# Encoder layer with grouped experts: the first expert tile's rows summed on chip by 0/1 columns, and expert 1's upper weight rows loaded after them

## The chip, the cores and the metric

One core of one Trainium2 chip runs the kernel. The metric is device time in microseconds of one execution; the median of three executions stands for the kernel, and less is better. PE is TensorE, DVE is VectorE, ACT is ScalarE, POOL is GpSimd and SP is SyncE, which issues most DMAs.

## The reference, cut to what matters

The layer has a token mixer (convolution branch and chunked attention) and then a mixture of experts on 1024 tokens of 1024 numbers. The change lies where the second begins. `x1` below is the first layer norm's output.

```python
def grouped_moe(h, w_router, b_router, w_gate_up, w_down):
    t = h.reshape(-1, d)                                   # 1024 x 1024
    logits = (t @ w_router + b_router).astype(jnp.float32) # 16 experts in 4 groups
    ...                                                    # best group, top 2 inside it
    for e in range(N_EXPERTS):
        g, u = jnp.split(t @ w_gate_up[e], 2, axis=-1)     # 1024 -> 2 x 512
        out = out + combine[:, e:e + 1] * ((jax.nn.silu(g) * u) @ w_down[e])
    return out.reshape(b, s, d)

x = layer_norm(ALPHA * x + mixed, ln1_g[l], ln1_b[l])
x = layer_norm(ALPHA * x + grouped_moe(x, ...), ln2_g[l], ln2_b[l])
```

All numbers are float32. Each token goes to two experts, and the kernel computes only those pairs.

## The kernel before, in words

**Tiles.** The 2048 pairs of token and expert are sorted by expert into tiles of 128 slots, every expert starting a tile of its own. Tile 0 is expert 0's first 128 pairs, and tile 1 belongs to expert 1 here. For each tile the kernel gathers 128 rows of `x1` from DRAM (`x1_dram`) into `xg`, transposes them on PE into `ps` banks 0 and 1 (`transpose_x`, L1626), splits the result into a high part (ACT, `x_t`, L1766) and a low part (DVE, `x_t`, L1932), multiplies by the gate and up weights (`up_rows`, L1634: for each of 8 weight rows 2 x 3 products of 512 columns), forms silu and product, transposes, and multiplies by the down weights. The result is added to `acc_dram` with a scatter.

**Weights.** `gu` has two places, each with 8 rows of 8 KB per partition, from 64 KB to 192 KB of the memory. Experts take turns. A place is loaded in four pairs of rows (`load_gu`, L1402, 1 MB each) by SP, which waits before each until the same pair of the expert before has landed, and, from expert 2 on, until PE is done with the rows that lay there. ACT writes the high part of a row (`gu_high`, L1452), DVE the low part (`gu_low`, L1458). Rows 4 to 7 of expert 1's place are 96 to 128 KB, which is where `x1` lies. The down weights (`dn_raw`, 2 MB) have one place, loaded by `load_dn` (L1411) when DVE has ended the low parts of the expert before.

**Order around the change.** Each engine's order is written out by hand. The last batch of router work is tokens 768 to 1023 (blocks 6 and 7). On PE (L1611 to L1624): last scores (`logits`), first positions (cumulative counts of expert 0's tokens), token ids of tile 0 (`first_ids`, the 0/1 columns `hot_0` times token numbers), positions of all experts, with idle products (`idle_products`, L1606: products nobody reads) between and behind. Then (L1688 to L1698):

```python
        transpose_x(0)
        slot_ids(0)
        pe.wait_ge(tx_lo, 1)
        pe.wait_ge(tot_set, 1)
        up_rows(0, set_1, range(1), 6)
        slot_ids(1)
        up_rows(0, set_1, range(1, KC // 2), 6)
        pe.wait_ge(tx_lo, 2)
        up_rows(0, set_1, range(KC // 2, KC - 1), 6)
        transpose_x(1)
        up_rows(0, set_1, range(KC - 1, KC), 6)
```

`slot_ids(c)` (L1677) waits for `hot_a[c]` and gives ids, slots and weights of all tiles. DVE (`vector_part`, L1938) computes the router's last batch, the hot columns of tile 0, the id of each slot of tile 0 (L1951), then slots: positions (L1962 to L1976), `hot_b` (L1980 to L1982), `hot_a[0]` (L1984), the low parts of tile 0's rows, `hot_a[1]`, then the tables by which every engine finds its expert, parity and end (until `tables` and `slots_ok`, L2011). POOL (`pool_part`, L1465) waits for all of `x1_dram`, gathers tile 0 by L1951's ids, later tile 1 by `ids_i` (L2003). ACT (`scalar_part`, L1759) splits expert 1's rows 0 to 5, then copies tile 0's high parts, then splits rows 6 and 7, then expert 0's four down rows (L1824), then tile 1's copy. SP (`sync_part`, L1414) waits for the stores of `x1`, loads expert 1's rows 4 to 7, expert 0's down weights, stores the column of sums (L1423), and waits for the tables before expert 2's loads.

## Time and profile before

| | us |
|---|---|
| median of 3 executions (lowest, highest) | 1136.28 (1134.98, 1137.42) |
| the profiled execution, its own time | 1138.08 |
| its span in the profile | 1136.3 |
| PE busy | 1101.5 (97%) |
| DVE busy | 803.9 (71%) |
| ACT busy | 529.4 (47%) |
| POOL busy | 234.3 (21%) |

The span is from the first to the last recorded instruction; the profiled execution's own time has 1.8 us around it. Instruction times are microseconds from the span's start. PE's busy time is modelled from pipelined products, so neighbouring records overlap in the timeline. A float32 product that is not a transpose shows as two records. A granted clock (PEclk) of 1.00 is 2.4 GHz, 0.50 is 1.2 GHz. The part of the span that concerns the change is from 690 (the last block of `x1`) to about 800 (tile 4).

### The profile page before, as it was taken

What the parts mean: (1) busy time and instruction counts of PE and PEld (TensorE: products, weight loads), DVE (VectorE), ACT (ScalarE), POOL (GpSimd) and SP (SyncE); (2) the same over time, 40 slices, a digit from 0 to 9 for tenths busy, and PEclk for the clock granted to TensorE, in tenths of its full rate; (3) what the DMA queues carried; (4) which work ended last, traced back from release to release, by engine and by line L of the source; (5) the groups of instructions that cost most, each with busy time, mean ns of one, the idle gap of its engine ahead of it and who ended that gap; (6) DMA issues with size and microseconds to landing.
All of it is one profiled execution on the core that took longest, in us unless ns stands there. A gap on an engine that the chain in (4) does not pass through costs nothing.

```text
span 1136.3 us, 16979 instructions
## 1 busy us (share of the span) xinstructions
PE 1101.5 (97%) x5563; PEld 915.1 (81%) x5564; DVE 803.9 (71%) x1154; ACT 529.4 (47%) x786; POOL 234.3 (21%) x190
## 2 busy tenths in 40 slices
PE   8999999999999999999999999999999999999984
PEld 7888888888978889878888887787888888888762
DVE  5799999935357765665685586798588556548767
ACT  5111112223456755645331124377578545548755
POOL 0000000000056864757000000124122111212220
PEclk9999999999999999999999998899999999999988
DMA  7121333233111010271731336589999876699966
GB/s 264 56 84 56 86 100 111 76 110 93 56 37 43 19 43 1 96 295 37 268 143 43 148 119 247 220 317 362 335 328 383 299 236 190 226 364 335 356 196 247
DMA packets 49797, 199.57 MB, mean 176 GB/s; under 512 B 7248, under 2 KB 7632, under 8 KB 47680
## 3 DMA queue, kind: packets, MB, share of 16 engines
q1 hardware_dynamic: 43536, 176.19, 41.7%
q0 software_dynamic: 6192, 22.49, 8.0%
q8 instruction: 40, 0.66, 0.2%
q14 instruction: 29, 0.24, 0.1%
HBM read 166.21 MB, written 32.52 MB: 175 GB/s over the span
## 4 chain that ended last, share of the span: by engine, by line
PE 84%; DMA 5%; DVE 4%; ACT 2%; POOL 2%; issue 2%; DVEq 0%; ACTq 0%; SPq 0%; POOLq 0%
PE ps L542 16%; PE ps L544 16%; PE ps L543 15%; PE ps L1562 9%; PE ps L1564 9%; PE ps L1563 8%; DMA gu<-in_wexp 3%; PE ps L642 2%; PE ps L628 2%; PE ps L614 2%; PE ps L1631 1%; PE ps L1558 1%; PE ps L1658 1%; POOL pr L497 1%; PE ps L1546 1%
## 5 line engine op out<-in xcount | busy, mean ns | idle before, releaser
L542 PE MATMUL ps<-xh,wh 128*128 128x512 f32 x512 | 203.3, 397 | 1.9 <-DVE xl L1028 1.6
L544 PE MATMUL ps<-xh,wl 128*128 128x512 f32 x512 | 199.5, 390 | 0.0
L543 PE MATMUL ps<-xl,wh 128*128 128x512 f32 x512 | 199.4, 390 | 0.0
L497 POOL TENSOR_SCALAR pr<-pr,rinv 128x640 f32<-128x640 f32 (+4 forms) x64 | 95.4, 1502 | 379.7 <-DVE rinv L1151 379.5
L1462 DVE TENSOR_TENSOR gu<-gu (+1 forms) x128 | 148.6, 1220 | 33.3 <-issue 22.9
L1050 DVE SCALAR_TENSOR_TENSOR cv<-u,dw_t,cv 128x1024 f32<-128x1024 f32 x120 | 154.1, 1284 | 3.7
L1562 PE MATMUL ps<-gu,xgh 128*128 x336 | 133.3, 397 | 3.2 <-DVE xgl L1936 2.2
L1456 ACT ACTIVATE gu<-gu (+1 forms) x128 | 124.3, 1050 | 25.8 <-DMA gu<-in_wexp 18.3
L1564 PE MATMUL ps<-gu,xgl 128*128 x336 | 131.2, 391 | 0.0
L1563 PE MATMUL ps<-gu,xgh 128*128 x336 | 130.8, 389 | 0.0
L542 PEld LDWEIGHTS ps<-xh,wh 128*128 128x128 f32 x512 | 96.1, 188 | 25.4 <-issue 6.3
L544 PEld LDWEIGHTS ps<-xh,wl 128*128 128x128 f32 x512 | 96.1, 188 | 20.3
L543 PEld LDWEIGHTS ps<-xl,wh 128*128 128x128 f32 x512 | 96.2, 188 | 19.3 <-issue 0.5
L861 ACT ACTIVATE wh<-raw 128x1024 fp32r<-128x1024 f32 x52 | 54.7, 1059 | 98.7 <-DMA raw<-in_wblk 98.4
L1023 DVE TENSOR_TENSOR wl<-raw,wh 128x1024 fp32r<-128x1024 f32 x40 | 50.3, 1259 | 47.3 <-ACT wh L861 47.1
L2028 DVE TENSOR_TENSOR dn_l<-dn_raw,dn_h 128x1024 fp32r<-128x1024 f32 x60 | 69.6, 1220 | 11.0 <-ACT dn_h L1779 10.1
L1562 PEld LDWEIGHTS ps<-gu,xgh 128*128 128x128 f32 x336 | 63.1, 188 | 16.9 <-issue 4.6
L1564 PEld LDWEIGHTS ps<-gu,xgl 128*128 128x128 f32 x336 | 63.0, 188 | 13.5
L1563 PEld LDWEIGHTS ps<-gu,xgh 128*128 128x128 f32 x336 | 63.2, 188 | 12.5
L1562 PE MATMUL ps<-dn_h,hbh 128*128 128x512 f32 x168 | 68.0, 405 | 1.6 <-DVE hbl L2032 1.5
L1564 PE MATMUL ps<-dn_h,hbl 128*128 128x512 f32 x168 | 66.3, 394 | 0.0
L1563 PE MATMUL ps<-dn_l,hbh 128*128 128x512 f32 x168 | 66.2, 394 | 0.0
(273 smaller groups left out, 2038.5 us busy)
## 6 DMA issues: line engine op xcount, KB each, us to landing
gu<-in_wexp SPq DMA_DIRECT2D x64, 1024.0 KB, 8.9
dn_raw<-in_wexp SPq DMA_DIRECT2D x16, 2048.0 KB
raw<-in_wblk SPq DMA_DIRECT2D x52, 512.0 KB, 4.2
gate_cols<-gst SPq DMA_DIRECT2D x16, 512.0 KB, 5.2
xf<-acc_rows SPq DMA_DIRECT2D x8, 512.5 KB, 8.0
xraw<-in_xT SPq DMA_DIRECT2D x8, 512.0 KB, 7.4
gcm<-gate_cols SPq DMA_DIRECT2D x8, 512.0 KB, 7.0
gam<-gate_cols SPq DMA_DIRECT2D x8, 512.0 KB, 15.2
```

Of the source, the lines that this page charges most:

```text
L497: pool.tensor_scalar(pr[n % 3][:, h, 0:nt * P], pr[n % 3][:, h, 0:nt * P], rinv[:, n % 3, h:h + 1], None, ALU.mult).then_inc(p_ready, 1)
L542: pe.matmul(o, a_h, b_h, start=first, stop=False)
L543: pe.matmul(o, a_h, b_l, start=False, stop=False)
L544: return pe.matmul(o, a_l, b_h, start=False, stop=last)
L861: act.activation(hi, src, ACT.Copy).then_inc(w_hi, 1)
L1050: dve.scalar_tensor_tensor(out=cv[:, j, :], in0=tap, scalar=w, in1=cv[:, j, :], op0=ALU.mult, op1=ALU.add).then_inc(conv_d, 1)
L1456: eng.activation(gu[:, par, k, 0, :], gu[:, par, k, 1, :].bitcast(F32), ACT.Copy).then_inc(gu_hi, 1)
L1462: eng.tensor_tensor(gu[:, par, k, 1, :], gu[:, par, k, 1, :].bitcast(F32), gu[:, par, k, 0, :], ALU.subtract).then_inc(gu_lo, 1)
L1562: pe.matmul(o, a_h, b_h, start=first, stop=False)
L1563: pe.matmul(o, a_h, b_l, start=False, stop=False)
L1564: return pe.matmul(o, a_l, b_h, start=False, stop=last)
L2028: dve.tensor_tensor(dn_l[:, k, :], dn_raw[:, k, :], dn_h[:, k, :], ALU.subtract).then_inc(dn_lo, 1)
```

## The change

Tile 0 is no longer gathered. Its transposed rows are the sum over the eight token blocks of `x1[:, t, chunk]` times the 0/1 columns `hot_0` of that block: 64 float32 products of 128 columns that add up in `ps` banks 0 and 1, where the transposes used to put them. Blocks 0 to 2 and 3 to 5 come before and after the positions, in place of idle products; blocks 6 and 7 come in two halves of four chunks, each with its own `tx_done`. `id0` and the id products go. The tiles' counts of `tx_done` and `gath` move by one.

As `x1` is read on chip until the last of these products, expert 1's rows 4 to 7, which lie on it, are loaded when `tx_done` is 2, after expert 0's down weights. ACT copies half 0, splits row 4, copies half 1, splits rows 5 to 7. DVE takes the low part of half 0 ahead of `hot_b` and of half 1 ahead of both `hot_a`. On PE the first positions come before the last scores, and two weight rows come before both sets of slot products. `x1_dram` has a row of zeros in front, so that an empty slot reads row 0 and ids need no subtraction; tile 1's gather waits for all rows of `x1_dram`.

```diff
--- before.py
+++ after.py
@@ -83,7 +83,7 @@
...
                   w_r, b_r, wexp, ln2_g, ln2_b, consts, out):
-    x1_dram = nc.dram_tensor("x1_rows", (SEQ, D), F32, kind="Internal").ap()
+    x1_dram = nc.dram_tensor("x1_rows", (1 + SEQ, D), F32, kind="Internal").ap()
     acc_dram = nc.dram_tensor("acc_rows", (SEQ + P, D + 1), F32, kind="Internal").ap()
@@ -225,7 +225,6 @@
...
         ident = ident_t[:]
-        id0 = tiny("id0", [P, 1], I32)
         one_i = tiny("one_i", [P, 1], I32)
@@ -424,6 +423,7 @@
...
                 sp.dma_start(acc_dram[SEQ:SEQ + P, :], zeros[:]).then_inc(zero_out, 16)
+                sp.dma_start(x1_dram[0:1, :], zeros[0:1, 0:D]).then_inc(zero_out, 16)
                 for n in range(RING, B_V[0] + RING):
@@ -473,7 +473,7 @@
...
                         sp.dma_start(upto_t[:], consts[:, C_UPTO:C_WIDTH]).then_inc(cst_in, 16)
-                    sp.dma_start(x1_dram[P * t:P * t + P, :], x1[:, t, :]).then_inc(x1_out, 16)
+                    sp.dma_start(x1_dram[1 + P * t:1 + P * t + P, :], x1[:, t, :]).then_inc(x1_out if t < EARLY_BLOCKS else acc_out, 16)
                     sp.dma_start(acc_dram[P * t:P * t + P, 0:D], x1[:, t, :]).then_inc(acc_out, 16)
@@ -1300,6 +1300,7 @@
...
 EARLY = 5
+EARLY_BLOCKS = 6
@@ -1309,22 +1310,23 @@
...
+    row_in, wr_in, cst_in, wo_done, x1_ok, x1_out, acc_out, xres_ok, zero_out = (
+        m[k] for k in "row_in wr_in cst_in wo_done x1_ok x1_out acc_out xres_ok zero_out".split())
+    ROWS_OUT = 16 * (2 * TT - EARLY_BLOCKS)
@@ -1412,16 +1414,17 @@
...
     def sync_part(sp):
-        sp.wait_ge(x1_out, 16 * TT)
-        sp.wait_ge(acc_out, 16 * TT)
+        sp.wait_ge(x1_out, 16 * EARLY_BLOCKS)
+        sp.wait_ge(acc_out, ROWS_OUT)
         sp.wait_ge(xt_r, TT)
-        load_gu(sp, 1, pairs=range(2, 4))
         sp.wait_ge(lg_done, TT)
         load_dn(sp, 0)
+        sp.wait_ge(tx_done, 2)
+        load_gu(sp, 1, pairs=range(2, 4))
...
         sp.dma_start(acc_dram[0:SEQ, D:D + 1].rearrange("(t p) c -> p t c", p=P), x1_tot[:], allow_slow_non_contiguous=True).then_inc(acc_out, 16)
-        sp.wait_ge(ids_done, 3)
+        sp.wait_ge(ids_done, 2)
         sp.wait_ge(tables, 1)
@@ -1473,8 +1476,8 @@
...
                 pool.tensor_tensor(sums[:, t, :], sums[:, t - 1, :], both[:, NE * t:NE * t + NE], ALU.add).then_inc(sums_ok, 1)
-        pool.wait_ge(x1_out, 16 * TT)
-        pool.wait_ge(acc_out, 16 * TT)
+        pool.wait_ge(x1_out, 16 * EARLY_BLOCKS)
+        pool.wait_ge(zero_out, 32)
         pool.wait_ge(xt_r, TT)
@@ -1501,28 +1504,27 @@
...
         def step(i, has_store=True):
-            pool.wait_ge(tx_done, i + 1)
+            pool.wait_ge(tx_done, i + 2)
             gather(i + 1)
...
-        pool.wait_ge(id0_ok, 1)
-        gather_of(id0[:, 0:1])
+        pool.wait_ge(acc_out, ROWS_OUT)
         pool.wait_ge(ids_ok, 1)
-        pool.wait_ge(tx_done, 1)
+        pool.wait_ge(tx_done, 2)
         gather_of(ids_i[:, 1:2])
...
         step(1, False)
-        pool.wait_ge(acc_out, 16 * TT + 16)
+        pool.wait_ge(acc_out, ROWS_OUT + 16)
         step(2)
...
-        pool.wait_ge(gath, total * 16)
+        pool.wait_ge(gath, end1 * 16)
         pool.tensor_copy(to_last[:], to_i[:, bass.ds(end1, 1)]).then_inc(toc, 1)
@@ -1577,6 +1579,7 @@
...
             else:
+                pe.wait_ge(sums_ok, 6)
                 pe.matmul(ps[:, 2, 0:2], ones[:], sums[:, 5:6, 0].broadcast_to([P, 2]), start=True, stop=False)
@@ -1596,12 +1599,18 @@
...
-        def first_ids(h):
-            pe.wait_ge(hot, h + 1)
-            for t in range(6) if h == 0 else range(6, TT):
-                last = pe.matmul(ps[:, 0, 0:1], hot_0[t // 4][:, t % 4, :], tok[:, t:t + 1], start=t == 0, stop=t == TT - 1)
-            if h:
-                last.then_inc(ids_done, 1)
+        def row_products(blocks, chunks):
+
+            for t in blocks:
+                pe.wait_ge(hot, 1 + t // EARLY_BLOCKS)
+                for k in chunks:
+                    last = pe.matmul(psf[:, P * k:P * k + P], x1[:, t, P * k:P * k + P], hot_0[t // 4][:, t % 4, :],
+                                     start=t == 0 and k % 4 == 0, stop=t == TT - 1 and k % 4 == 3)
+            return last
+
+        def first_rows():
+            for h in range(2):
+                row_products(range(EARLY_BLOCKS, TT), range(KC // 2 * h, KC // 2 * h + KC // 2)).then_inc(tx_done, 1)
@@ -1612,21 +1621,17 @@
...
         transpose_x1(pe, TT - 1)
-        idle_products(5)
+        first_positions(0)
         logits(pe, TT - 1)
-        first_positions(0)
-        first_ids(0)
+        row_products(range(3), range(KC))
+        first_positions(1)
         positions(0)
-        idle_products(7)
-        first_positions(1)
-        first_ids(1)
         positions(1)
-        idle_products(16)
+        row_products(range(3, EARLY_BLOCKS), range(KC))
         def transpose_x(i):
-            pe.wait_ge(gath, i * 16 + 16)
-            if not (isinstance(i, int) and i == 0):
-                pe.wait_ge(tx_lo, 2 * i if isinstance(i, int) else i * 2)
+            pe.wait_ge(gath, i * 16)
+            pe.wait_ge(tx_lo, 2 * i if isinstance(i, int) else i * 2)
             for k in range(KC):
@@ -1685,13 +1690,13 @@
...
         set_1 = bass.ds(pe.value_load(one_i[0:1, 0:1], min_val=0, max_val=1), 1)
-        transpose_x(0)
-        slot_ids(0)
+        first_rows()
         pe.wait_ge(tx_lo, 1)
         pe.wait_ge(tot_set, 1)
-        up_rows(0, set_1, range(1), 6)
+        up_rows(0, set_1, range(2), 6)
+        slot_ids(0)
         slot_ids(1)
-        up_rows(0, set_1, range(1, KC // 2), 6)
+        up_rows(0, set_1, range(2, KC // 2), 6)
         pe.wait_ge(tx_lo, 2)
@@ -1761,15 +1766,20 @@
...
         act.activation(x1_tot[:], logits_of(0, TT)[:, :, NE:NE + 1], ACT.Copy).then_inc(tot_set, 1)
-        gu_high(act, 1, place_of(1), range(6))
+        gu_high(act, 1, place_of(1), range(4))
         def x_t(i):
-            act.wait_ge(tx_done, i + 1)
+            act.wait_ge(tx_done, i + 2)
             if not (isinstance(i, int) and i < 2):
...
                 act.activation(hi[:, c], psf[:, c], ACT.Copy).then_inc(tx_hi, 1)
+
+        def first_x_t(h):
+            c = halves(0)[h]
+            act.wait_ge(tx_done, h + 1)
+            act.activation(xgh[:, c], psf[:, c], ACT.Copy).then_inc(tx_hi, 1)
@@ -1815,8 +1825,10 @@
...
-        x_t(0)
-        gu_high(act, 1, place_of(1), range(6, KC))
+        first_x_t(0)
+        gu_high(act, 1, place_of(1), range(4, 5))
+        first_x_t(1)
+        gu_high(act, 1, place_of(1), range(5, KC))
         act.wait_ge(dn_in, 16)
@@ -1884,7 +1896,7 @@
...
-    def route_first(dve, b, meanwhile=lambda: None):
+    def route_first(dve, b):
@@ -1893,7 +1905,6 @@
...
         V.tensor_tensor(by_te(p), by_te(p), over(top, n, NE), ALU.subtract).then_inc(r_exp_in, 1)
-        meanwhile()
         dve.wait_ge(r_exp, b + 1)
@@ -1929,16 +1940,16 @@
...
-    def x_t(dve, i):
+    def x_t(dve, i, which=(0, 1)):
         hi, lo = (xgh2, xgl2) if isinstance(i, int) and i == 1 else (xgh, xgl)
-        for h, c in enumerate(halves(i)):
+        for h, c in ((h, halves(i)[h]) for h in which):
             dve.wait_ge(tx_hi, i * 2 + (h + 1))
...
     def vector_part(dve):
-        route_first(dve, 2, lambda: first_hot(dve, 0))
+        first_hot(dve, 0)
+        route_first(dve, 2)
         route_second(dve, 2)
-        first_hot(dve, 1)
@@ -1947,8 +1958,7 @@
...
         link(V.reduce_sum(wgt[:, :, :], tc4, AX.X))
-        dve.wait_ge(ids_done, 1)
-        V.tensor_scalar(id0[:], ps[:, 0, 0:1], -1.0, 0.0, ALU.add, ALU.max).then_inc(id0_ok, 1)
+        first_hot(dve, 1)
         top = s8[:, 0, 0:TT]
@@ -1974,17 +1984,17 @@
...
         link(V.tensor_tensor(hi, place, lo, ALU.subtract))
+        x_t(dve, 0, (0,))
         by_c = lambda a: a.rearrange("p (c t) -> p c t", c=2)
...
         link(V.tensor_tensor(mine, mine, tok.unsqueeze(1).unsqueeze(3).broadcast_to([P, 2, TT, TAB]), ALU.mult))
+        x_t(dve, 0, (1,))
         for c in range(2):
...
                             ALU.is_equal).then_inc(hot, 1)
-            if c == 0:
-                x_t(dve, 0)
@@ -1999,8 +2009,8 @@
...
         link(V.scalar_tensor_tensor(out=tab[:, T_SPLIT_GU, :], in0=et, scalar=NE - 1.5, in1=fst, op0=ALU.is_lt, op1=ALU.mult))
-        dve.wait_ge(ids_done, 3)
-        V.tensor_scalar(ids_i[:], ps[:, 5, 0:TAB], -1.0, 0.0, ALU.add, ALU.max).then_inc(ids_ok, 1)
+        dve.wait_ge(ids_done, 2)
+        V.tensor_scalar(ids_i[:], ps[:, 5, 0:TAB], 0.0, 0.0, ALU.add, ALU.max).then_inc(ids_ok, 1)
         link(V.tensor_scalar(rows_i[:], cum, -1.0, 4.0, ALU.add, ALU.mult))
```

## Rows read from the trace of the kernel before

**Rows 1.** The page: busy time and share of the span of each engine.

```profile
PE 1101.5 (97%) x5563; PEld 915.1 (81%) x5564; DVE 803.9 (71%) x1154; ACT 529.4 (47%) x786; POOL 234.3 (21%) x190
```

**Rows 2.** Chain that ended last, 688 to 830: start us, us, what.

```profile
699.60 1.93 PE ps L1558 x16
...
719.86 1.24 DVE hot_a L1984
721.14 2.00 PE ps L1680 x16
...
724.59 1.73 PE ps L1680 x16
...
734.59 0.89 PE ps L1631 x8
...
749.83 19.64 DMA gu<-in_wexp
769.56 19.35 DMA gu<-in_wexp
...
794.14 0.50 PE ps L1562
```

**Rows 3.** Stretches of 2 us: engines' busy us, PEclk, DMA share, GB/s.

```profile
694.00:696.00 2.00, 2.00 (x8) 1.57 (x8) 1.96 (x3) 0.00 (x0) 0.00 (x0) 0.64 0.95 340
...
698.00:700.00 2.00, 2.00 (x13) 1.48 (x12) 0.56 (x3) 1.51 (x2) 0.44 (x2) 1.00 1.03 414
...
704.00:706.00 2.00, 2.00 (x14) 2.00 (x15) 1.75 (x8) 2.00 (x3) 0.00 (x0) 0.70 0.47 78
...
716.00:718.00 2.00, 2.00 (x7) 1.52 (x6) 1.79 (x7) 0.00 (x0) 0.00 (x0) 0.50 0.81 252
718.00:720.00 2.00, 2.00 (x11) 1.64 (x10) 1.90 (x4) 0.00 (x0) 0.00 (x0) 0.89 0.03 10
...
746.00:748.00 2.00, 2.00 (x11) 1.65 (x10) 2.00 (x3) 2.00 (x3) 0.00 (x0) 1.00 0.00 0
...
750.00:752.00 2.00, 2.00 (x12) 1.71 (x11) 2.00 (x2) 2.00 (x3) 1.47 (x1) 1.00 1.04 434
```

**Rows 4.** Timeline of SP's DMA issues: start us, us, queue, line, op, tiles.

```profile
704.02 0.90 SPq L1409 DMA_DIRECT2D gu<-in_wexp  x2
...
747.12 0.34 SPq L1412 DMA_DIRECT2D dn_raw<-in_wexp  x1
```

**Rows 5.** Timeline of DVE: start us, us, line, op, tiles, [idle before <-releaser].

```profile
713.84 0.29 DVE L1962 TENSOR_TENSOR wide<-ps,cst 128x128 f32<-128x128 f32 x1 [0.62 <-PE ps L1597]
...
717.48 0.17 DVE L1976 TENSOR_TENSOR rt_b<-rt_b 128x16 f32<-128x16 f32 x1
...
719.14 0.69 DVE L1982 TENSOR_TENSOR hot_b<-hot_b,cst 128x512 f32<-128x512 f32 x1
...
722.50 1.22 DVE L1984 TENSOR_TENSOR hot_a<-cst,rt_b 128x1024 f32<-128x1024 f32 x1
...
728.32 0.19 DVE L2011 SCALAR_TENSOR_TENSOR to_i<-ps,rt_b 128x32 int32<-128x32 f32 x1
...
743.61 3.49 DVE L2016 TENSOR_TENSOR dn_l<-dn_raw,dn_h 128x1024 fp32r<-128x1024 f32 x3
```

**Rows 6.** Timeline of PE: start us, us, line, op, tiles, records.

```profile
694.10 2.96 PE L1609 MATMUL ps<-mh 128*128 128x512 f32 x7
...
703.51 1.05 PE L1602 MATMUL ps<-cst,hot_0a 128*128 128x1 f32 x8 [1.56 <-DVE hot_0b L1910]
...
713.58 6.18 PE L1609 MATMUL ps<-mh 128*128 128x512 f32 x16
```

**Rows 7.** Timeline of ACT: start us, us, line, op, tiles.

```profile
708.86 2.00 ACT L1456 ACTIVATE gu<-gu 128x1024 fp32r<-128x1024 f32 x2 [2.56 <-DMA gu<-in_wexp]
720.66 1.08 ACT L1772 ACTIVATE xgh<-ps 128x512 fp32r<-128x512 f32 x2 [9.80 <-PE ps L1631]
...
728.60 3.91 ACT L1824 ACTIVATE dn_h<-dn_raw 128x1024 fp32r<-128x1024 f32 x4 [4.96 <-DVE to_i L2011]
```

More of the change, by code:

```diff
@@ L1302 @@
 EARLY = 5
+EARLY_BLOCKS = 6
 def moe(nc, sem, m):
-    (x1, x1t, hot_a, hot_b, wr_t, ones, rt_a, rt_b, rank_a, rank_b, slot_i, mh, sums, xgh2, xgl2, hot_0, both, upto_t, val, wide, tc, id0, one_i, init_p, wo_add, gu, dn_h, dn_l, dn_raw, xg, xgh, xgl, hb, hbh, hbl, ys,
+    (x1, x1t, hot_a, hot_b, wr_t, ones, rt_a, rt_b, rank_a, rank_b, slot_i, mh, sums, xgh2, xgl2, hot_0, both, upto_t, val, wide, tc, one_i, init_p, wo_add, gu, dn_h, dn_l, dn_raw, xg, xgh, xgl, hb, hbh, hbl, ys,
      xf, g2_b, b2_b, rows_l, norm_l, ys2, diag, squares, x1_tot, w_last, to_last, cst, eps2, st6, mv, rstd, nmr, wgt, ids_i, id_now, to_i, to_now, w_slot, tab, cum_i, ends_i, rows_i, br_b,
      ps, psf, ident) = (m[k] for k in (
-         "x1 x1t hot_a hot_b wr_t ones rt_a rt_b rank_a rank_b slot_i mh sums xgh2 xgl2 hot_0 both upto_t val wide tc id0 one_i init_p wo_add gu dn_h dn_l dn_raw xg xgh xgl hb hbh hbl ys "
+         "x1 x1t hot_a hot_b wr_t ones rt_a rt_b rank_a rank_b slot_i mh sums xgh2 xgl2 hot_0 both upto_t val wide tc one_i init_p wo_add gu dn_h dn_l dn_raw xg xgh xgl hb hbh hbl ys "
          "xf g2_b b2_b rows_l norm_l ys2 diag squares x1_tot w_last to_last cst eps2 st6 mv rstd nmr wgt ids_i id_now to_i to_now w_slot tab cum_i ends_i rows_i br_b "
@@ L1318, in moe @@
     wexp, ln2_g, ln2_b, out, x1_dram, acc_dram = (m[k] for k in "wexp ln2_g ln2_b out x1_dram acc_dram".split())
-    row_in, wr_in, cst_in, wo_done, x1_ok, x1_out, acc_out, xres_ok = (
-        m[k] for k in "row_in wr_in cst_in wo_done x1_ok x1_out acc_out xres_ok".split())
+    row_in, wr_in, cst_in, wo_done, x1_ok, x1_out, acc_out, xres_ok, zero_out = (
+        m[k] for k in "row_in wr_in cst_in wo_done x1_ok x1_out acc_out xres_ok zero_out".split())
+    ROWS_OUT = 16 * (2 * TT - EARLY_BLOCKS)
     gu_in = [sem(f"gu_in{j}") for j in range(4)]; dn_in = sem("dn_in")
@@ L1326, in moe @@
     m_ready = sem("m_ready"); pos_done = sem("pos_done"); hot = sem("hot"); ids_done = sem("ids_done")
-    tables = sem("tables"); ids_ok = sem("ids_ok"); id0_ok = sem("id0_ok"); sums_ok = sem("sums_ok")
+    tables = sem("tables"); ids_ok = sem("ids_ok"); sums_ok = sem("sums_ok")
     idc = sem("idc"); toc = sem("toc"); diag_ok = sem("diag_ok"); slots_ok = sem("slots_ok"); id_set = sem("id_set"); gath = sem("gath")
```

## Prediction

> **What bounds the kernel now.** The page comes first: PE is busy 97% of the span and its clock is full nearly everywhere [rows 1]. Such a kernel moves only where PE waits, idles or runs slow, so the next view is the chain of work that ended last, over the stretch that the diff touches [rows 2]. It is to be read as a relay. The last router scores end at 701.5. DVE's slot arithmetic leads to `hot_a`, which ends at 721.1 and releases PE's slot products; six weight rows of tile 0 follow, then the transposes of tile 1 at 734.59. After tile 1's products the chain is two weight transfers of over 19 us each, and PE has the baton again at 794.14 and keeps it for the remaining tiles. What moves the transposes at 734.59 moves those transfers and the end with them, unless a gap takes it up.
>
> Is there such a gap? The stretches of two microseconds say no [rows 3]: the DMA engines stand still in 746 to 748 and are full in 750 to 752, at 434 GB/s. What restarts them is the load of expert 1's down weights, issued at 747.12 [rows 4], as DVE ends the low parts of expert 0's at 747.1 [rows 5], a run of DVE work that begins with tile 1's low parts. The last pair of expert 3's weights follows at 749.83, when PE has ended tile 1's rows. So the DMA-bound stretch starts when tile 1 lets it start, and I carry a shift of the transposes one to one into the end.
>
> **The change, from 699 on.**
>
> PE's own work. A row product is a float32 product of 128 columns in two records, as the slot products are (8 products, 16 records). 64 of them make 128 records. The full-clock prices nearest to it are the slot products, 1.73 us for 16, and the scores, 1.93 for 16 [rows 2], so 0.108 to 0.121 a record; I take 0.11. At the lower clock a record costs about twice that, 0.215. Twenty-four products before the positions cost 48 x 0.11 = 5.3, the next 24 again 5.3, each half of the last 16 products 16 x 0.11 = 1.8. Taken away are 28 idle products, 16 id records and one set of transposes, but the 16 idle products of 6.18 us [rows 6] only fill the wait for the gather. The removed gather itself (POOL, queue and landing) lies in that same wait, so its removal is worth only what the new path is shorter.
>
> The start. The first positions now stand before the last scores. They can run in the wait for the copy of x1t, so the scores move by 0.1 at most, to 701.6. Moving the first hot columns on DVE ahead of the last router batch costs nothing: DVE waits there for the scores. The time that it frees behind the exponential is used by nothing later, as is seen below.
>
> The clock. The granted clock was down by half in 694 to 696 after thin score products and short gaps, was back at 1.00 in 698 to 700 after seven idle products from 694.1 on, fell again in 704 to 706 after the thin products and a gap of 1.56 us, and came back in 718 to 720 behind the sixteen idle products from 713.58 on [rows 3, 6]. So it took 3.9 us of dense work in one place and some 4.9 in the other. In the new order the five idle products before the scores are gone and PE has only the first positions and the scores from 698.4 to 701.6: this looks like the first of these falls. I charge one stretch at half clock at the start of the row products, 3.9 us long, a loss of 1.95. Ends: 0 (the denser products arrive in time) and the whole of 48 + 18 + 48 records at half, 114 x 0.105 = 12.
>
> PE then: row products 701.6 + 5.3 + 1.95 = 708.9; three sets of positions, 18 records at 0.12 = 2.1, to 711.0; DVE could start its slot arithmetic 2.7 before the 713.84 of now [rows 5]. Row products to 716.3; half 0 of the last ones to 718.1; half 1 to 719.9. DVE needs 3.8 (713.84 to 717.65 [rows 5]) and would be through at 715, but now it waits for half 0's copy: 718.3 + 0.55 (ACT, 1.08 for two [rows 7]) + 0.1 + 0.7 = 719.7. Then the three `hot_b` steps, 717.65 to 719.83 today [rows 5], take 2.2, to 721.9. The early positions have bought nothing.
>
> The new wait. Expert 1's rows 4 to 7 lie on x1's space, so SP issues their two transfers only after half 1 is out of PE, at 720.2. ACT's order is: copy half 0, split row 4, copy half 1. Splitting row 4 needs the first of those transfers. The same transfer today was issued at 704.02 and released ACT at 708.86 [rows 4, 7], so 4.7 us, and I take that: row 4's data at 724.9, its split (half of 2.00 [rows 7]) to 725.9, half 1's copy to 726.5. Ends: one megabyte at the 434 GB/s of a full stretch [rows 3] needs 2.4 us for its bytes alone; behind a full queue one took 19.6 [rows 2], but here the queue is empty, so the near row counts. What is queued behind the waiting ACT instruction? DVE's low part of half 1, and behind that on DVE both `hot_a`. Low part to 727.3, first `hot_a` to 728.6, second to 729.8; now they end at 721.1 and 723.7 [rows 2, 5]: 7.5 and 6.1 later. And on PE, behind the two weight rows that it can do (2 x 1.38, one row being (734.59 - 726.32)/6 [rows 2], 719.9 to 722.7), stands the first slot product set. PE is idle for 5.9 us.
>
> From there: slot products 3.5, five weight rows 6.9, transposes at 728.6 + 10.4 = 739.0, against 734.59. The idle stretch costs clock besides: longer than the gap of 1.56 before which the clock fell [rows 3, 6]. One more stretch of 3.9 us at half, 1.95: 740.9. Ends: 0, and 5.9 if the slot products are too thin to lift it (3.5 + 2.4). A rule speaks here against the change: the Trainium skill, in "TensorE: Matmul & The Clock Gate", section "Why this matters for your kernels", wants no idle gaps of PE between bursts, since the clock then goes back to its half rate; left aside, the sum would be 1.95 less.
>
> Side paths. ACT: slots ready at 728.51 now [rows 5], 4.8 after the second `hot_a`; so 734.6, and the four down rows (3.91 [rows 7]) end at 738.5, which leaves 2.4 us for the table load before PE's transposes begin: covered. Tile 1's gather starts with the ids, which come some 6 us later as the transposes do, so it has as much time as now. The column of x1's sums is now stored behind the new transfers; only the scatter of tile 0's outputs needs it. Expert 0's down weights load earlier, which nothing waits for. The two waits of POOL and the zero row cost nothing: POOL idles. Expert 2's weights start with the tables, some 6 us later, and had landed before 746 [rows 3]; the restart is as much later.
>
> **Sum.** 740.9 - 734.6 = +6.3 us, of which 3.9 is clock. The profiled execution took 1138.08 (span 1136.3, 1.8 around it), 1.8 above the median of 1136.28. It would go to 1144.4, the median to 1142.6.
>
> **Rivals.**
> 1. *The same wait, the clock kept.* Both losses away: +2.4, 1138.7; with one of them, +4.4, 1140.7. For it: dense float32 work follows at once, and the early fall may come too late to matter. Against: idle of 5.9.
> 2. *The products are dear.* If weight loads do not hide behind the streams of 128 columns, or the clock stays down through the row products, they double: 128 x 0.105 = 13 us more at most, 7 if it is half of them: 1149 to 1156. For it: 716 to 718 ran at half clock although PE was full [rows 3], and no row here shows a float32 product of 128 columns that is not a transpose. Against: the slot products at 0.108 and PE's rises after 4 to 5 us.
> 3. *Faster: the upper rows' transfer is no obstacle.* The transposes would be level with now if the clock stayed full and row 4's data landed 2.3 us after its issue (4.7 less the +2.4 of rival 1); from there down it is a gain, at best with half 1's copy waiting for nothing. Then `hot_a` follows `hot_b` at 722, and PE saves the rows done before, -2.0: 1134.3. For it: the DMA queue is otherwise empty there. Against: 4.7 us measured for the same transfer, and 2.4 for its bytes alone.
> 4. *The delay is absorbed.* If the shift fell in a gap of the DMA-bound stretch, no change, 1136 to 1138. Against: the restart at 747.12 is itself behind tile 1.
>
> **Chances.** My sum with one or two clock stretches 0.55; rival 1 (+1.5 to +4) 0.17; rival 2 0.13; rival 3 0.07; rival 4 0.08. A measurement of this kernel tells 0.2%, some 2.3 us, from no change. Slower: 0.55 + 0.13 of rival 1 + 0.13 = 0.81; same: 0.08 of rival 4, 0.04 of rival 1 = 0.12; faster 0.07. The range reaches down to 1137.8 (rival 1 with a quick transfer) and up to 1149.5 (half of rival 2), leaving out rivals 3 and 4 nearly whole and the top of rival 2.
>
> **What would show it.** ACT's split of row 4 idle before it on the transfer for over 3 us, with half 1's copy behind it; DVE's low part of half 1 waiting for ACT; PE idle some 6 us ahead of the first slot product; `hot_a` ending near 728.6; transposes near 741; expert 1's down load near 753; granted clock about 0.5 in some 4 us after 701 and again after PE's idle stretch. I am wrong if the slot products start before 723, if the clock never falls, or if tile 1's shift is gone by the tile at 794.

## The result and the profile after

In interleaved runs on one chip the changed kernel took 1147.76 us (median of 5, 1147.71 to 1149.88) against 1137.42 for the kernel before (median of 5, 1134.98 to 1138.71): a ratio of 1.0096 [1.0082, 1.0109]. It is slower by 10.3 us, where 6.3 were forecast. The profiled execution took 1147.75, span 1145.9, which is 9.6 over the span before.

The page's busy line, as in [rows 1]:

```profile
PE 1108.0 (97%) x5639; PEld 923.8 (81%) x5640; DVE 803.8 (70%) x1153; ACT 529.1 (46%) x786; POOL 228.5 (20%) x189
```

PE has 76 instructions more and 6.5 us more of busy time; the other engines do what they did. So the kernel has no new bound. The chain of work that ended last, as in [rows 2] (start us, us, what), shows the place:

```profile
720.93 5.02 DMA gu<-in_wexp
725.98 1.06 ACT gu L1459
727.04 0.49 ACT xgh L1782
727.62 0.69 DVE xgl L1947
728.32 1.15 DVE hot_a L1996
729.50 7.09 PE ps L1685 x32
...
745.68 0.89 PE ps L1636 x8
...
779.97 19.64 DMA gu<-in_wexp
...
804.83 0.50 PE ps L1564
```

Read from the top, this is one late transfer handed from engine to engine: DMA, ACT's split of row 4, ACT's copy of half 1, DVE's low part, `hot_a`, and only then PE. Before, the same stretch of the chain was DVE's own slot arithmetic. The transposes of tile 1 start 11 us later than in [rows 2], and PE gets the baton back at 804.83 instead of 794.14, so 10.7 of it are still there.

The timelines of SP, ACT, DVE and POOL (start us, us, engine, line, op, tiles, [idle before <-releaser]), as in [rows 4, 5, 7], put the waits beside the chain:

```profile
720.93 0.90 SPq L1411 DMA_DIRECT2D gu<-in_wexp  x2
...
758.21 0.34 SPq L1414 DMA_DIRECT2D dn_raw<-in_wexp  x1
```

```profile
725.98 1.06 ACT L1459 ACTIVATE gu<-gu 128x1024 fp32r<-128x1024 f32 x1 [6.23 <-DMA gu<-in_wexp]
726.94 0.58 ACT L1782 ACTIVATE xgh<-ps 128x512 fp32r<-128x512 f32 x1
```

```profile
719.85 0.69 DVE L1947 TENSOR_TENSOR xgl<-ps,xgh 128x512 fp32r<-128x512 f32 x1 [4.06 <-ACT xgh L1782]
...
727.62 0.69 DVE L1947 TENSOR_TENSOR xgl<-ps,xgh 128x512 fp32r<-128x512 f32 x1 [5.03 <-ACT xgh L1782]
```

```profile
737.90 1.17 POOL L1485 DMA_INDIRECT xg<-x_rows,ids_i  x1 [38.83 <-DVE ids_i L2013]
```

ACT idles 6.23 on the transfer and the copy stands right behind. PE's timeline, as in [rows 6]:

```profile
699.31 2.81 PE L1560 MATMUL ps<-wr_t,x1t 128*128 128x17 f32 x16
701.96 8.00 PE L1607 MATMUL ps<-hot_0a,x 128*128 128x128 f32 x48
...
713.59 7.31 PE L1607 MATMUL ps<-hot_0b,x 128*128 128x128 f32 x64
...
729.50 7.09 PE L1685 MATMUL ps<-hot_b,hot_a 128*128 128x64 f32 x32 [5.81 <-DVE hot_a L1996]
...
745.51 1.04 PE L1636 MATMUL ps<-ident_t,xg 128*128 128x128 f32 x8
...
749.45 0.49 PE L1564 MATMUL ps<-gu,xgh 128*128 x1 [1.52 <-DVE xgl L1947]
```

64 records of row products take 7.31 us, 0.114 each: that is their full-clock price. The first 48 take 8.00, or 0.167: a part of them ran at half clock. The 32 records of slot products take 7.09, or 0.22, wholly at half. The stretches of 2 us, as in [rows 3] (busy us of PE, PEld, DVE, ACT, POOL, then granted clock, DMA share, GB/s):

```profile
698.00:700.00 2.00, 1.12 (x11) 1.16 (x11) 0.81 (x5) 1.62 (x2) 0.44 (x2) 1.00 1.02 416
700.00:702.00 2.00, 2.00 (x13) 2.00 (x12) 0.88 (x2) 0.00 (x0) 0.00 (x0) 0.54 0.53 217
...
706.00:708.00 2.00, 2.00 (x15) 2.00 (x15) 1.73 (x8) 0.90 (x1) 0.00 (x0) 0.75 0.94 393
...
726.00:728.00 2.00, 0.00 (x0) 0.00 (x0) 0.38 (x1) 2.00 (x3) 0.00 (x0) 0.87 1.03 372
...
734.00:736.00 2.00, 2.00 (x12) 2.00 (x11) 0.00 (x0) 0.00 (x0) 0.00 (x0) 0.50 0.00 0
...
740.00:742.00 2.00, 2.00 (x8) 1.60 (x7) 2.00 (x3) 2.00 (x3) 0.00 (x0) 0.72 0.85 244
```

There are two falls of the clock to 1.2 GHz. The first follows PE's 1.60 us of idle time and thin positions, from about 700 to 707. The second follows the idle stretch, from about 727.5 to 741.1: nearly five microseconds into the dense weight rows that come after the slot products.

### The profile page after: what moved, and what is told of

It is laid out like the page before. It is cut to its first block, busy times and chain, and to the rows that moved or that the text cites. A ratio compares the mean times of both kernels' runs of the same rounds, so it can differ in the third digit from the quotient of the medians.

```text
span 1145.9 us, 17133 instructions
## 1 busy us (share of the span) xinstructions
PE 1108.0 (97%) x5639; PEld 923.8 (81%) x5640; DVE 803.8 (70%) x1153; ACT 529.1 (46%) x786; POOL 228.5 (20%) x189
## 4 chain that ended last, share of the span: by engine, by line
PE 85%; DVE 5%; DMA 3%; ACT 2%; issue 2%; POOL 2%; ACTq 0%; DVEq 0%; SPq 0%; POOLq 0%
PE ps L542 16%; PE ps L544 15%; PE ps L543 15%; PE ps L1564 9%; PE ps L1566 9%; PE ps L1565 9%; DMA gu<-in_wexp 2%; PE ps L642 2%; PE ps L628 2%; PE ps L614 2%; PE ps L1607 1%; PE ps L1636 1%; PE ps L1560 1%; POOL pr L497 1%; PE ps L1663 1%
## 5 line engine op out<-in xcount | busy, mean ns | idle before, releaser
L1566 PEld LDWEIGHTS ps<-gu,xgl 128*128 128x128 f32 x336 | 63.6, 189 | 13.7
```

The lines of the kernel that those rows point to most:

```text
L1566: return pe.matmul(o, a_l, b_h, start=False, stop=last)
```

## The experiments

Sessions share their runs of the kernel before; its medians were 1137.63 for experiments 1 to 4 (14 runs), 1137.54 for 5 to 8 (21 runs) and 1138.49 for 9 to 11 (18 runs). The kernel before differs by about 1 us between sessions, so each run has its ratio to the kernel before of its own session beside its median, with a 95% interval.

**1. ACT's order.** The wait taken from half 1's copy, nothing else. Each edit is against the changed kernel unless it says otherwise:

```diff
         first_x_t(0)
-        gu_high(act, 1, place_of(1), range(4, 5))
         first_x_t(1)
-        gu_high(act, 1, place_of(1), range(5, KC))
+        gu_high(act, 1, place_of(1), range(4, KC))
```

> Changed kernel, ACT copies half 1 before it splits row 4 of expert 1. Theory (the copy behind the row's transfer holds DVE's low part, hot_a and the slot products, and PE's idle time costs clock): half 1's copy at 721.4 instead of 726.94, first hot_a over at 724.5, PE idle under 1.5 us, clock full after 707, transposes of tile 1 near 735, so the kernel before plus 0 to 1 us, 10 us less than the changed kernel. Rival (the row products and the lost idle products are the cost, the wait is incidental): 3 to 5 us slower than before stay. Rival (the late transfer itself is the cost, by tile 1's upper rows): no gain against the changed kernel.

Measured: 1142.86 (1140.30 to 1143.49), 1.0044 [1.0029, 1.0059]. About half of the loss is gone (4.9 us by the medians), not all of it: 5.2 us over the kernel before are left, where 0 to 1 were forecast. PE's timeline of this kernel:

```profile
724.56 3.79 PE L1685 MATMUL ps<-hot_b,hot_a 128*128 128x64 f32 x32 [0.82 <-DVE hot_a L1995]
...
736.44 1.09 PE L1636 MATMUL ps<-ident_t,xg 128*128 128x128 f32 x8 [1.20 <-DMA xg<-x_rows,ids_i]
...
741.15 0.49 PE L1564 MATMUL ps<-gu,xgh 128*128 x1 [2.22 <-DVE gu L1465]
```

PE idles 0.82 instead of 5.81 and the slot products run at full clock. But now the transposes wait for tile 1's gather, and the first product of tile 1 starts 4.7 after the transposes. In the kernel before it was 3.4:

```profile
727.32 0.94 POOL L1482 DMA_INDIRECT xg<-x_rows,ids_i  x1 [12.52 <-DVE ids_i L2003]
```

```profile
734.43 1.03 PE L1631 MATMUL ps<-ident_t,xg 128*128 128x128 f32 x8
...
737.85 0.49 PE L1562 MATMUL ps<-gu,xgh 128*128 x1 [1.01 <-DVE xgl L1936]
```

In this experiment the gather is issued at 729.98 and lands as the idle time ends, at 736.4: 6.4 us. In the kernel before it had 7.11 from issue to use, so it was covered by well under a microsecond. Of such a DMA the Trainium skill ("DMA: Bandwidth & Descriptors", "Anatomy of one DMA — SWDGE (gpsimd) path") says about 2.0 us plus the bytes at 436 GB/s, an estimate of 3.2 us for 128 rows of 4 KB; the measurement is twice that, and decides.

The profile does not hold the whole of the 5.2 us. The profiled execution is the quickest of the five (1140.30), and its transposes are only 2.0 later than in the kernel before. Its mean granted clock is 0.990, that of the other four 0.986 to 0.988, so they have probably lost more to a low clock, at places that no trace shows.

**2. Idle products in PE's wait**, to keep the clock but not remove the wait: `idle_products(25)` between the two early weight rows and the slot products.

> Changed kernel with 25 idle products of 512 columns in PE's wait ahead of the first slot product (25 x 0.23 = 5.8 us at full clock); the wait stays. Theory (5.9 us of the change's cost are clock after the idle stretch, the rest the wait itself): slot products 3.5 instead of 7.1 us, transposes of tile 1 near 740 instead of 745.7, 4 to 5.5 us over the kernel before. Rival (the wait alone costs, the clock was low for another reason): 9 to 11 us over it as the changed kernel.

Measured: 1147.87 (1145.96 to 1148.80), 1.0088 [1.0065, 1.0112], no gain. PE's timeline:

```profile
727.92 3.79 PE L1685 MATMUL ps<-hot_b,hot_a 128*128 128x64 f32 x32 [0.19 <-DVE hot_a L1997]
...
740.00 1.09 PE L1636 MATMUL ps<-ident_t,xg 128*128 128x128 f32 x8 [1.41 <-DMA xg<-x_rows,ids_i]
...
744.65 0.49 PE L1564 MATMUL ps<-gu,xgh 128*128 x1 [2.17 <-DVE gu L1465]
```

The transposes come at 740.00, as forecast, 5.5 earlier than in the changed kernel. Of this 1.6 is not the edit's: the early stretch at half clock was shorter in this execution, so the late rows were issued at 719.32 in place of 720.93. The other 3.9 are: from the first slot product to the transposes it takes 12.08 us in place of 16.01, with 1.41 of waiting for the gather inside, so the late clock stretch costs some 5.3 at its place. Little of it reaches the end. PE is 4.8 earlier at tile 1's first product (744.65 against 749.45), 3.2 at tile 2's transposes (757.78 against 760.95), as the clock falls within tile 1 (0.50 in 746 to 748), 2.8 at the end of the stall (801.99 against 804.83) and 3.0 at the last tile's transposes (1081.02 against 1084.07). Of these 3.0, 2.2 go in the last tile and the last layer norm, where the granted clock from 1100 to 1146 is 0.76 here and 0.83 in the changed kernel: the span, 1145.1, is 0.8 shorter, and the medians are level. So part of the late stretch hid the gather, and the rest was given back by other falls of the clock; why those came is not shown.

**3. The pair that row 4 needs, issued as soon as block 3's products are out**, so ACT waits for nothing at its old place in the order:

```diff
+        sp.wait_ge(blocks_used, 1)
+        load_gu(sp, 1, pairs=range(2, 3))
         sp.wait_ge(tx_done, 2)
-        load_gu(sp, 1, pairs=range(2, 4))
+        load_gu(sp, 1, pairs=range(3, 4))
...
-        row_products(range(3, EARLY_BLOCKS), range(KC))
+        row_products(range(3, 4), range(KC)).then_inc(blocks_used, 1)
+        row_products(range(4, EARLY_BLOCKS), range(KC))
```

> Changed kernel, all orders kept, but the transfer of rows 4 and 5 is issued once block 3's products are out of PE (near 713.7 instead of 720.9; these rows lie on blocks 0 to 3 of x1 alone). Theory: row 4's data at 718.5 to 719, before half 0's copy, so ACT splits it at 719.7 and half 1's copy waits 0.1 us for nothing but PE; first hot_a over near 724.7, PE idle about 1.5 us, the kernel before plus 0 to 1.5 us. Rival (order of the queues matters whatever the transfer does): over 3 us slower than before.

Measured: 1142.15 (1139.36 to 1143.58), 1.0038 [1.0026, 1.0050], 4.5 us over the kernel before, where 0 to 1.5 were forecast. It agrees with experiment 1 within their intervals: that the transfer is late and that ACT stands behind it are one and the same cause. The slot products start at 726.10 after 0.81 of idle time, and again the transposes wait 1.40 for the gather. The clock falls once more here, in 743 to 746, within tile 1.

**4. DVE's order**: both `hot_a` ahead of half 1's low part, ACT's order left as it is.

> Changed kernel with ACT still waiting for row 4's transfer before half 1's copy, but DVE makes both hot_a before half 1's low part. Theory (the wait costs only through hot_a behind it on DVE): hot_a over at 723.8 and 725.0, slot products run from 723.9 at full clock, half 1's low part at 728 with PE in rows 2 and 3, transposes near 734.5, the kernel before plus or minus 1 us. Rival (half 1's lateness itself holds PE's rows 4 to 6): transposes at 728 + 4.2 at the earliest, which is not later than 734.5 either, so a slower result would mean that something else waits for half 1: 3 us or more.

Measured: 1143.90 (1142.03 to 1146.14), 1.0060 [1.0038, 1.0082], outside the forecast of 1 us either way. PE's timeline:

```profile
722.99 3.79 PE L1685 MATMUL ps<-hot_b,hot_a 128*128 128x64 f32 x32 [0.23 <-DVE hot_a L1995]
...
737.91 1.97 PE L1636 MATMUL ps<-ident_t,xg 128*128 128x128 f32 x8 [4.23 <-DMA xg<-x_rows,ids_i]
```

The slot products no longer wait, but the tables and ids behind the low part on DVE do: ids at 730.40, gather at 731.59, and PE idles 4.23 there. A wait that is taken from one consumer is handed to the next in the same queue.

**5. The wait alone, put into the kernel before**: gathered tile 0, idle products and all; only expert 1's late rows are loaded after tile 0's transposes, and ACT copies half 0, splits row 4, copies half 1.

```diff
-        load_gu(sp, 1, pairs=range(2, 4))
         sp.wait_ge(lg_done, TT)
         load_dn(sp, 0)
+        sp.wait_ge(tx_done, 1)
+        load_gu(sp, 1, pairs=range(2, 4))
...
-        x_t(0)
-        gu_high(act, 1, place_of(1), range(6, KC))
+        act.activation(xgh[:, 0:HALF], psf[:, 0:HALF], ACT.Copy).then_inc(tx_hi, 1)
+        gu_high(act, 1, place_of(1), range(4, 5))
+        act.activation(xgh[:, HALF:D], psf[:, HALF:D], ACT.Copy).then_inc(tx_hi, 1)
+        gu_high(act, 1, place_of(1), range(5, KC))
```

> The kernel before with one thing of the change: the transfers of expert 1's rows 4 to 7 issued once tile 0's transposes are done, and ACT splitting row 4 between the two halves of tile 0's copy; gather, ids and idle products stay. Theory (the new wait, passed on by hot_a, and the clock behind it are the cost): row 4's data near 725.9, half 1's copy over at 727.5, second hot_a at 729.4, PE idle 5 us ahead of the second set of slot products, these and the first weight rows at half clock; 8 to 10 us slower than before, nearly the change's whole cost. Rival (the row products, the lost idle products or the order of PE's rows carry a good part): 5 us or less.

Measured: 1144.30 (1142.86 to 1145.63), 1.0064 [1.0046, 1.0081]: 6.8 us over the kernel before, between the forecast's 8 to 10 and the rival's 5, so the late rows alone make some two thirds of the whole. ACT's and PE's timelines:

```profile
723.43 1.06 ACT L1457 ACTIVATE gu<-gu 128x1024 fp32r<-128x1024 f32 x1 [4.44 <-DMA gu<-in_wexp]
```

```profile
726.88 3.67 PE L1681 MATMUL ps<-hot_b,hot_a 128*128 128x64 f32 x16 [3.93 <-DVE hot_a L1988]
...
739.96 1.03 PE L1632 MATMUL ps<-ident_t,xg 128*128 128x128 f32 x8
```

16 records of slot products in 3.67 us are 0.23 each: half clock again, after 3.93 of idle time.

**6. Experiment 1 with six idle products back before the first positions** (`idle_products(6)` after `transpose_x1`).

> As e1_act_order, with six idle products before the first positions (some of the idle work that the change took out). Theory (the early stretch at half clock costs 2 us): row products at 0.113 us a record from 702 on, first_rows over near 719, everything to the gather of tile 1 about 2 us earlier than in e1_act_order, 2 us less in time. Rival (that stretch is hidden, since hot_a and the gather of tile 1 bound): under 1 us less.

Measured: 1139.44 (1136.60 to 1141.99), 1.0014 [1.0003, 1.0025]. The gain over experiment 1 is 3.4 us by the medians, where 2 were forecast. PE's timeline:

```profile
699.20 1.94 PE L1560 MATMUL ps<-wr_t,x1t 128*128 128x17 f32 x16
700.99 5.60 PE L1607 MATMUL ps<-hot_0a,x 128*128 128x128 f32 x48
```

The first 48 records take 5.60 us in place of 7.13, and the scores 1.94 in place of 3.58: with idle products in front again there is no early stretch at half clock.

**7. The two early weight rows held back until `hot_a` is there**, so that 512-column products and not slot products follow the idle stretch.

> Changed kernel with the two weight rows held until the first hot_a is there, so PE is idle from 720.9 and starts near 729.5 with products of 512 columns instead of slot products of 64. Theory (the slot products do not bring the clock back, products of 512 columns do in 4 to 5 us): clock full from 734 on, slot products near 735 to 739 at 0.11 a record, transposes near 745, within 1 us of the changed kernel although 2.8 us of work was moved behind the wait. Rival (slot products bring it back as well and something else kept it low to 741): clock low until 741 here too, transposes near 749.

Measured, in one run: 1152.95. PE's timeline:

```profile
729.70 0.79 PE L1564 MATMUL ps<-gu,xgh 128*128 x1 [8.97 <-DVE hot_a L1997]
...
734.22 3.68 PE L1685 MATMUL ps<-hot_b,hot_a 128*128 128x64 f32 x32
```

After a longer idle stretch (8.97) the clock was back 3.6 us into the weight rows, and the slot products ran at 0.115 a record. This is the part in which the forecast's 3.9 us holds. The total was forecast level and is 5 us more. The transposes come at 745.68, as before, but tile 1's first products start at 750.34 at half clock, and at tile 2's transposes PE is 2.5 behind the changed kernel (763.45 against 760.95). It is 3.6 behind from tile 10 on (908.02 against 904.39), and the last 1.6 come behind the last transposes. Those I did not follow further, and it is a single run.

**8. All orders together**: experiment 6, and DVE makes `hot_b` and `hot_a` ahead of both low parts, and PE makes the slot products right behind the row products, all weight rows after them.

> The change with its orders mended: six idle products before the first positions; DVE makes both hot_a before tile 0's low parts; PE does both slot products right behind the row products and all weight rows after them; ACT copies both halves before row 4. Theory (bound by hot_a, slot products, ids and then the gather of tile 1 that takes 6.4 us, which begins at 730.0 in e1_act_order and at 727.3 before): slot products from 718.5, gather issued near 723.3 and landed near 730, seven weight rows to 731.5 to 732.5, transposes then: 2 to 3 us less than the kernel before. Rival (some other chain has its turn, such as the tables, ACT's down rows behind the late split rows or expert 2's load): within 1 us of it.

Measured: 1137.92 (1136.58 to 1139.38), 1.0003 [0.9994, 1.0012]. Slot products start at 717.34 and the transposes at 731.02, 3.4 earlier than in the kernel before, and the time is level with it, where 2 to 3 us less were forecast. ACT's timeline says why:

```profile
727.74 2.01 ACT L1459 ACTIVATE gu<-gu 128x1024 fp32r<-128x1024 f32 x2 [0.56 <-DMA gu<-in_wexp]
729.65 3.89 ACT L1835 ACTIVATE dn_h<-dn_raw 128x1024 fp32r<-128x1024 f32 x4
733.55 1.28 ACT L1839 ACT_TABLE_LOAD   x1
...
734.96 1.06 ACT L1777 ACTIVATE xgh<-ps 128x512 fp32r<-128x512 f32 x2
```

Tile 1 has been in the banks since 732, and its copy waits behind the down rows, which stand behind the late upper rows. PE idles 3.01 and its clock falls to 0.50 in 738 to 740.

**9. ACT's late work put behind tile 1's copy**: experiment 8, and

```diff
-        for k in range(FC):
+        for k in range(2):
             act.activation(dn_h[:, k, :], dn_raw[:, k, :], ACT.Copy).then_inc(dn_hi, 1)
...
-        act.activation(st6[:, 0, 0, 1:2], eps2[:], ACT.Silu)
         x_t(1)
+        act.activation(st6[:, 0, 0, 1:2], eps2[:], ACT.Silu)
         silu(0)
+        for k in range(2, FC):
+            act.activation(dn_h[:, k, :], dn_raw[:, k, :], ACT.Copy).then_inc(dn_hi, 1)
```

> As the run with all orders (1137.92), but ScalarE issues two of its four copies of the down rows before tile 1's own copy, loads its function table behind that copy, and makes the other two after it. Theory (in that run tile 1's first weights were held by ScalarE's queue of late down rows): tile 1's copy starts at about 732 us in place of 734.96, tile 1's first products at 734.5 to 735.7 in place of 736.52, the time 1 to 2.5 us under the run with all orders, 1135.5 to 1136.9. Rival: the wait passes to the next in the chain (the down rows' load, the clock), and the time is within 0.5 us of that run.

Measured: 1136.48 (12 runs, 1134.85 to 1138.21) against 1138.49 (18 runs), 0.9977 [0.9964, 0.9989]: the first version under the kernel before, by 2.0 us of the medians. PE's timeline:

```profile
731.58 1.09 PE L1637 MATMUL ps<-ident_t,xg 128*128 128x128 f32 x8 [0.82 <-DMA xg<-x_rows,ids_i]
...
736.24 0.50 PE L1564 MATMUL ps<-gu,xgh 128*128 x1 [2.17 <-DVE gu L1465]
```

Tile 1's copy starts at 732.71, as soon as the transposes allow. The idle 2.17 ahead of tile 1's first product is put down to the low part of a weight row on DVE. I do not take that name for shown: of the weight rows the source waits there for row 0's low part alone, which DVE had made by 727.2, and the one that DVE ends just before is row 3's. Experiments 1, 2, 3, 6 and 7 have the same 2.2. The register loads that PE makes there, for which it no longer has a lead once its queue has run dry at the gather, are a candidate that was not tested. The clock stays full. Here the gather took longer, issued at 723.33 and used at 731.58, beside the late weight transfers; that contention was not tested by itself.

**10. The changed kernel with only the six idle products.**

> The changed kernel with nothing but six idle products put back before the first positions. Theory (the gather's idle products had kept the clock up for the logits and row products): row products all at full clock from about 701 us, the time 2 to 3.5 us under the changed kernel, so 7 to 8.5 us over the kernel before. Rival: the early half clock is hidden behind the later wait for row 4's data, as PE waits for hot_a until 729 us anyway; then under 1 us of gain.

Measured: 1148.46 (1145.21 to 1148.69), 1.0074 [1.0049, 1.0099]; the changed kernel has 1.0096 [1.0082, 1.0109]. The intervals overlap and the medians differ by less than 1 us the other way, so the forecast's gain of 2 to 3.5 us is not told from none. The early clock is repaired and the slot products do start 2.7 earlier; PE's timeline and one stretch further on:

```profile
726.77 7.09 PE L1686 MATMUL ps<-hot_b,hot_a 128*128 128x64 f32 x32 [5.87 <-DVE hot_a L1997]
```

```profile
804.00:810.00 6.00, 6.00 (x21) 4.82 (x21) 5.69 (x6) 3.23 (x4) 1.07 (x1) 0.74 0.76 120
```

The down load is issued 2.5 earlier (755.69), the stall ends 1.6 earlier (803.19), and then the clock falls for a while in 804 to 810, where the changed kernel had 1.00. From 816 on both are level. The stage's gain is there and is given back behind the next stall in this execution; three of the other four runs ended within 0.6 us of it, the fifth 2.9 quicker.

**11. A longer wait**: the changed kernel with expert 0's down weights moved ahead of the late rows on SP, so behind `tx_done`.

> The changed kernel with expert 0's down weights loaded ahead of expert 1's two upper rows, so that row 4's data arrives one transfer, some 5 us, later. Theory (ScalarE's wait for row 4 is passed on whole, by half 1's copy, VectorE's low part and hot_a, to the slot products): ScalarE's split of row 4 begins at about 731 us in place of 725.98, slot products at 734.5 in place of 729.50, and 4 to 6 us are added to the time. Rival: there is slack behind the wait, and under 2 us are added.

Measured: 1151.88 (1151.66 to 1153.67), 1.0113 [1.0086, 1.0141]. By the medians it is 4.1 us slower than the changed kernel, by the ratios some 1.9, with intervals that overlap, so the total alone does not settle it. ACT's and PE's timelines:

```profile
729.78 1.06 ACT L1459 ACTIVATE gu<-gu 128x1024 fp32r<-128x1024 f32 x1 [11.31 <-DMA gu<-in_wexp]
```

```profile
733.30 7.09 PE L1685 MATMUL ps<-hot_b,hot_a 128*128 128x64 f32 x32 [10.86 <-DVE hot_a L1996]
```

ACT's wait for row 4 is 5.1 us longer than in the changed kernel (11.31 against 6.23), and PE's wait for `hot_a` is longer by the same (10.86 against 5.81): the wait is passed on whole, through three engines. The slot products start only 3.8 later than there, since the row products ended 1.2 earlier in this execution (expert 0's down weights, which now wait for them, are issued at 719.72, where the changed kernel issued rows 4 to 7 at 720.93). 2.7 of the 3.8 are left at the transposes (748.18), as the clock came back some 9 us after the first slot product instead of some 11.6, and 4.0 are there at the end of the span.

## Why the prediction was right and wrong

The sign and the chain of the wait were right; the size was off by 4 us of 10, and the step that failed is the second clock term, "One more stretch of 3.9 us at half, 1.95": 5.7 were lost there. Step by step, starts in us, tile 1's transposes by the chain as in [rows 2]:

| step | forecast | profile after |
|---|---|---|
| row products start | 701.6 | 701.96 |
| SP issues rows 4 to 7 | 720.2 | 720.93 |
| ACT splits row 4 | 724.9 | 725.98 |
| slot products start | 728.6 | 729.50 |
| PE idle ahead of them | 5.9 | 5.81 |
| transposes of tile 1 | 740.9 | 745.68 |
| expert 1's down load | about 753 | 758.21 |

*The new wait: right.* Each link came in the forecast's order, and experiments 1, 3, 4, 5 and 11 show it as a cause and not only as a row of the chain: without it 4.9 us go, put alone into the kernel before it costs 6.8, and lengthened by 5.1 at ACT it is longer by 5.1 at PE. The transfer took 5.02 and not 4.7.

*The early clock stretch: right in kind, 1.95 taken.* Scores and 48 records took 10.81 us (2.81 + 8.00) against 7.54 in experiment 6 (1.94 + 5.60), so 3.3 lost; 0.9 of the slot products' delay is from this and the transfer. How much is lost here differs from one execution to the next: PE's instructions up to this place are the same in experiments 1 to 4, and their profiled executions took 10.7, 9.2, 12.0 and 9.2 us for them, so the 1.95 lies inside what can happen and one profile does not size it.

*The late clock stretch: the mis-sized term.* The sum took one more stretch of 3.9 us at half clock, 1.95. From slot products to transposes the profile has 16.01 us. At full clock the same work is 3.50 (experiment 9, 717.47 to 720.97) and 30 records of rows at 0.228, 10.3 together; so 5.7 were lost, close to the 5.9 that the working had named as the upper end. The 3.9 had been read behind idle products of 512 columns [rows 6], and behind an idle stretch rows of 512 columns did bring the clock back in 3.6 us (experiment 7), while the slot products of 64 columns ran all their 6.9 us at half here and in experiments 10 and 11, with 2 to 5 us of the weight rows behind them. With 5.7 in the place of 1.95 and the 0.9 of late arrival the forecast's 6.3 becomes 11.0; the transposes show 11.1. The trace of the kernel before already held a longer stretch than the 3.9. Its second fall begins at about 704.8 and ends at about 718.5, and seven idle products of 512 columns stand inside it from 706.24 on:

```profile
708.00:710.00 2.00, 2.00 (x8) 1.62 (x6) 0.00 (x0) 1.14 (x2) 0.00 (x0) 0.50 1.04 426
```

Counting from the sixteen idle products at 713.58 took 4.9 of these 13.7 us.

*"It has as much time as now": not shown wrong in the changed kernel, and the reason why the clock term is not worth its size.* The gather of tile 1 has 7.6 us from issue to use there (737.90 to 745.51) and is hidden, but only because the rows before it ran slow. Experiments 1, 2, 3, 4 and 6 all meet it, with PE idle 1.2 to 4.2 us. The side path lacked a price: issue to use was 7.11 in the kernel before, and the gather takes 6.3 to 6.7.

*One to one into the end: nearly.* 11.1 at the transposes, 11.1 at the down load, 10.7 at the end of the stall, 9.6 in the span and 10.3 in the medians.

*The rivals.* Rival 1 (clock kept) is experiment 2 in its place but not in its total. Rival 2 (dear products) fell: 0.114 a record at full clock; only a part of the first 48 ran at half. Rival 3 (faster) is not what the change does, but its conditions are what experiments 6, 8 and 9 make by hand: the clock, the copy that waits for nothing, and then ACT's queue as well. It ends at 0.9977. Rival 4 (absorbed) fell: 10.7 us are still there at 804.83.

By medians the 10.3 us are split so: 4.9 for ACT's wait with the clock stretch behind it (experiment 1), 3.4 for the missing idle products (6 against 1), 1.9 for a rest that was not split further (6 against before); experiments 8 and 9, which change the orders of DVE, PE and ACT, recover all of it. The runs are of different sessions, so each part is good to about 1 us. Such parts don't add up in any order, as experiment 10 shows: while the first remains, no gain from the second can be told.

What stays open: why experiment 7 lost another 2.7 us behind tile 2, why the clock falls again in tile 1 or after the stall in some kernels (experiments 2, 3, 7 and 10) and not in others, and how the parts look in executions that were not profiled. The Trainium skill ("TensorE: Matmul & The Clock Gate", "Part 1: The HAM clock gate") says that the number of slow products before a rise differs from run to run of the same kernel; the 9.2 to 12.0 us for the same PE instructions in experiments 1 to 4 agree with it.

## What to carry to other kernels

Removing a dependence that was hidden (the gather behind idle products) brings little by itself, while the buffer that its replacement holds longer can delay a transfer, and everything queued behind the first instruction that waits for that transfer, on each engine in turn, pays for it. So list the instructions queued behind a new wait and put first those that others need. When a stretch moves, price the transfers beside it from issue to use, for the slack may be under a microsecond; and take the time that the clock needs to rise from rows in which the same kind of product followed the idle time.

## What the runs showed of the hardware

- The clock rose 3.6 us into products of 512 columns after 8.97 us of idle time (experiment 7), but slot products of 64 columns, PE busy throughout, ran 6.9 us at half clock in three executions without a rise, and the row products of 128 columns, where they began at half, were back at full 5.0 us after their start in the changed kernel and 3.2 to 5.9 after it in experiments 1, 2, 3 and 7.
- The early stretch at half clock cost 1.7 to 4.5 us in four profiled executions with the same PE instructions up to there (experiments 1 to 4: 9.2 to 12.0 us for scores and 48 records, against 7.5 at full clock).
- Row products in float32 of 128 columns take 0.114 us a record (7.31 for 64), their weight loads hidden: 64 products cost some 15 us of PE.
- An indirect gather of 128 rows of 4 KB took 6.3 to 6.7 us from issue to the release of PE in experiments 1 to 4, 6 and 7, and 7.8 to 8.2 in experiments 8 and 9, beside two weight transfers.
- Wherever PE had to wait for the gather, tile 1's first weight product came 4.7 us after the transposes (4.65 to 4.73 in experiments 1 to 4, 6, 7 and 9), against 3.4 in the kernel before and 3.9 in the changed one. What makes up the 1.3 us was not tested.
